# The query projection moved from the projection stage into the recurrence of a one-core transformer layer

**Profile.** How to read it: one execution, slowest core, us unless ns; L and a number is a source line. 1 busy time by engine, 2 the same in 40 slices (tenths; PEclk the granted TensorE clock), 3 DMA queues, 4 the chain that set the end, 5 groups by cost and what they waited for, 6 DMA issues and landing times. The chain is left out here.

```text
span 1774.1 us, 26428 instructions
## 1 busy us (share of the span) xinstructions
PE 1654.1 (93%) x10427; PEld 780.2 (44%) x10427; DVE 500.4 (28%) x1163; ACT 485.7 (27%) x1146; POOL 202.2 (11%) x187
## 2 busy tenths in 40 slices
PE   7999999988889799999989999958999999999996
PEld 3545664555455355555535555432333333333332
DVE  2111200766764233333213333331211111111110
ACT  2254311555643345444210010101111111111111
POOL 0000000222222000000000000010111111111112
PEclk9999999999999899999899999968999999999998
DMA  4523100310037311010291222454999999999983
GB/s 144 158 70 107 48 0 1 105 37 30 24 100 244 98 40 50 30 59 18 89 362 60 95 83 72 187 194 185 379 383 389 412 391 394 403 401 388 408 329 81
DMA packets 82932, 312.72 MB, mean 176 GB/s; under 512 B 18488, under 2 KB 42336, under 8 KB 69232
## 3 DMA queue, kind: packets, MB, share of 16 engines
q1 hardware_dynamic: 62928, 230.95, 34.2%
q10 hardware_dynamic: 7344, 54.85, 7.4%
q0 software_dynamic: 12560, 25.52, 5.6%
HBM read 278.56 MB, written 54.20 MB: 188 GB/s over the span
## 5 line engine op out<-in xcount | busy, mean ns | idle before, releaser
L2282 PE MATMUL ps<-eg,xsT 128*32 128x512 f32 x1152 | 173.5, 604 | 4.5 <-DVE hid L2229 3.2
L2282 PE MATMUL ps<-ed,hT 128*32 128x512 f32 x1152 | 169.6, 593 | 6.2 <-DMA fd<-w_expert_down 4.6
L1537 PE MATMUL ps<-wg,xt 128*128 128x512 f32 x384 | 174.0, 601 | 0.0
L2282 PE MATMUL ps<-fg,xsT 128*32 128x512 f32 x384 | 173.0, 604 | 0.0
L2282 PE MATMUL ps<-eu,xsT 128*32 128x512 f32 x1152 | 169.6, 593 | 2.4 <-DMA fu<-w_expert_up 2.3
L2282 PE MATMUL ps<-fu,xsT 128*32 128x512 f32 x384 | 169.3, 594 | 0.0
L2282 PE MATMUL ps<-fd,hT 128*32 128x512 f32 x384 | 169.3, 594 | 0.0
L2217 DVE TENSOR_TENSOR xsT<-ps,wnT 128x512 f32<-128x512 f32 x48 | 30.9, 686 | 451.5 <-PE ps L2290 451.5
L286 PE MATMUL ps<-wbuf,wide 128*128 128x512 f32 (+1 forms) x360 | 145.5, 559 | 3.3 <-DMA wbuf<-w_in 2.8
L2024 PE MATMUL ps<-wo,mgT 128*128 128x512 f32 x288 | 131.3, 611 | 7.9 <-ACT mgT L1871 5.1
L2180 ACT ACTIVATE ys<-ps,slots 128x512 f32<-128x512 f32 x48 | 30.3, 683 | 319.8 <-PE ps L2282 277.7
(11 more groups left out here) (343 smaller groups left out, 2205.7 us busy)
## 6 DMA issues: line engine op xcount, KB each, us to landing
eg<-w_expert_gate SPq DMA_DIRECT2D x23, 2048.0 KB, 20.5
eu<-w_expert_up SPq DMA_DIRECT2D x23, 2048.0 KB, 21.4
ed<-w_expert_down SPq DMA_DIRECT2D x23, 2048.0 KB, 20.0
fg<-w_expert_gate ACTq DMA_DIRECT2D x7, 2048.0 KB, 18.0
fu<-w_expert_up ACTq DMA_DIRECT2D x7, 2048.0 KB, 15.7
fd<-w_expert_down ACTq DMA_DIRECT2D x7, 2048.0 KB, 15.8
gt<-g_dram SPq DMA_DIRECT2D x9, 1024.0 KB, 5.8
wbuf<-w_in SPq DMA_DIRECT2D x7, 1024.0 KB, 7.4
```

What stands on the lines that cost most here:

```text
L1537: mm = pe.matmul(ps[2 + (n + j) % 2][:, :], x, wg[j][:, k, :], start=(k == 0), stop=(k == KC - 1))
L2282: last = pe.matmul(bank[c, :], rows[:, c], mine if q < 3 else other, start=start, stop=stop)
```

**Timings so far.**

| | before |
|---|---|
| time, median of 3 | 1774.23 us (1772.53 to 1778.59) |
| time of the profiled execution | 1775.9 us |
| its span in the profile | 1774.1 us |
| TensorE busy (share of the span) | 1654.1 us (93%) |
| VectorE, ScalarE, GpSimd busy | 28%, 27%, 11% |
| TensorE busy, 250 to 290 us (end of `project`) | 40.00 of 40 us |
| TensorE busy, 330 to 350, 450 to 470 us (`recur`) | 18.91, 17.02 of 20 us |
| VectorE, ScalarE busy, 450 to 470 us | 13.03, 9.50 of 20 us |
| TensorE busy, 610 to 630 us (`attend`) | 15.15 of 20 us, granted clock 0.79 |
| DMA share, 550 to 590 us | 0.78, 251 to 254 GB/s |

**Reference program.**

```python
# mixer_inputs: w_in projects the normed x to hq, hf, hv, hg, aq, ak, av, ga, gb
q = rms_norm(aq.reshape(*lead, ATTN_HEADS, HEAD_DIM), q_gain)
k = rms_norm(ak.reshape(*lead, KV_HEADS, HEAD_DIM), k_gain)
...
o_p, s_p = hgrn2_scan(rec_p[0], rec_p[1], rec_p[2], rec_p[3], ...)     # the recurrence, in chunks
att_p = attend(blocks(q_p), banded(k_p, k_m), banded(v_p, v_m), bias_p, valid_p, attn_sinks[l])
...
merged = jax.nn.sigmoid(ga) * branch_rec + jax.nn.sigmoid(gb) * branch_att
return h + merged @ w_out                                               # merge_branches
...
hp = moe(hp, *ffn_w)                                                    # router, experts
```

**Modification.**

- The `aq` block leaves `project`. Its weights are loaded to SBUF as `waq` (2 MB), and in each slot of `recur` TensorE gets three fillers in place of two: the output gate, the merge gate, then the queries. ScalarE copies a tile's queries out of PSUM, a DMA stores them to a DRAM tensor, and at the end of `recur` two DMAs load them all into the SBUF tile that `attend` reads; ScalarE waits for these loads in `attend`.
- In `project` the fourth weight slot lies in the token buffer, no longer in the query tile. Its first load waits until the last token tile has been transposed.
- In `attend` the load of the second tile's tokens and the store of the first tile's gates stand ahead of 34 small copies, no longer behind them.
- In `merge` eight loads of router weights and tables go from ScalarE's queue to GpSimd's.
- The blocks end without the drain of GpSimd.

```diff
@@ project
-        wslot = [wbuf[:, n, :, :] for n in range(3)] + [wide_slot]
+        wslot = [wbuf[:, n, :, :] for n in range(3)] + [xbuf[:, :, :].rearrange("p a (k n) -> p (a k) n", n=512)]
...
-                  ("akv", C_AK, 256), ("aq", C_AQ, 512)]
+                  ("akv", C_AK, 256)]
...
+                    if u == 3:
+                        sp.wait_ge(s_xt, MT + 1)
...
                 if b == 3:
+                    sp.dma_start(T.waq[:, :, :], A.w_in[0].rearrange("(k p) n -> p k n", p=P)[:, :, C_AQ:C_AQ + AH * HD]).then_inc(T.s_waq, 16)
...
@@ every stage
-        block = ctx.enter_context(nc.Block())
+        block = ctx.enter_context(nc.Block(no_gpsimd_drain=True))
@@ recur, SyncE's queue
+            def store_queries(i):
+                sp.wait_ge(s_ac, i + 1)
+                sp.dma_start(T.aq_dram[i], aqs).then_inc(s_aw, 16)
...
+            sp.wait_ge(s_aj, NT)
+            sp.wait_ge(s_aw, 16 * NT)
+            sp.dma_start(T.aq[:, 0, :], T.aq_dram[0]).then_inc(T.s_aq0, 16)
+            sp.dma_start(T.aq[:, 1:, :], T.aq_dram[1:].rearrange("t p n -> p t n")).then_inc(T.s_aq, 16)
@@ recur, ScalarE
+            def queries(i):
+                act.wait_ge(s_aj, i + 1)
+                if later(i, 1):
+                    act.wait_ge(s_aw, 16 * i)
+                act.copy(aqs, psa[:, :]).then_inc(s_ac, 1)
...
                     if l == 2 and later(i, 1):
                         scales(i - 1)
+                        queries(i - 1)
@@ recur, TensorE
+            def queries(i, b, k):
...
+                mm = pe.matmul(psa[:, :], XK(b, k), T.waq[:, k, :], start=(k == 0), stop=(k == KC - 1))
...
-                    for k in (2 * slot, 2 * slot + 1):
-                        if k < KC:
-                            hg(i, n, k)
-                        elif not final:
-                            merge_gate(i, n, k - KC, psg)
+                    for f in range(3 * slot, 3 * slot + (4 if final and slot == SLEVELS else 3)):
+                        if f < KC:
+                            hg(i, n, f)
+                        elif final or f >= 2 * KC:
+                            queries(i, n, f % KC)
+                        else:
+                            merge_gate(i, n, f - KC, psg)
@@ attend, SyncE's queue: moved up, from behind the small copies
+            load(1, 2, 0)
+            store(ST, 0)
+            with nc.allow_non_contiguous_dma(reason="small tables"):
                 for j in range(STREAMS):
                     sp.dma_start(vmn[META:META + SLEN, j, :],
...
@@ attend, ScalarE
             def square(i):
+                if isinstance(i, int):
+                    act.wait_ge(T.s_aq if i else T.s_aq0, 16)
@@ merge: from ScalarE's queue to GpSimd's
+                pool.dma_start(wr_group[:, :, :], A.w_router_group[0].rearrange("(p k) n -> p k n", k=KC)).then_inc(s_wr, 16)
...
-                act.dma_start(wr_group[:, :, :], A.w_router_group[0].rearrange("(p k) n -> p k n", k=KC)).then_inc(s_wr, 16)
...
```

More of the change, by code:

```diff
@@ L140, in project @@
         wbuf = m.sb("wbuf", [P, 3, KC // 2, 512])
-        wide_slot = T.aq[:, 4:8, :]
-        wslot = [wbuf[:, n, :, :] for n in range(3)] + [wide_slot]
+        wslot = [wbuf[:, n, :, :] for n in range(3)] + [xbuf[:, :, :].rearrange("p a (k n) -> p (a k) n", n=512)]
         eneg = m.sb("eneg", [P, 2, 512])
@@ L182, in project @@
             else:
-                jobs += [(b, kind, t, 0) for t in range(MT + 1 if kind in ("hv", "akv") else NT)]
+                jobs += [(b, kind, t, 0) for t in range(MT + 1)]
             ends.append(len(jobs))
@@ L334, in _ @@
                 r = rows(a) if kind not in ("hf", "hq") else P
-                if kind in ("hv", "akv") and a == MT:
+                if a == MT and kind in ("hv", "akv"):
                     dst = T.v if kind == "hv" else T.akv
@@ L343, in _ @@
                     act.copy(T.akv[0:r, a, :], bank[0:r, 0:256]).then_inc(s_free[j % 4], 1)
-                elif kind == "aq":
-                    act.copy(T.aq[0:r, a, :], bank[0:r, :]).then_inc(s_free[j % 4], 1)
                 else:
@@ L522, in recur @@
         z = T.mixT[:, 8, HW:]
+        aqs = T.mixT[:, 5, HW:]
+        psa = ps[6]
+        s_aj = m.sem("r_aj")
+        s_ac = m.sem("r_ac")
+        s_aw = m.sem("r_aw")
         s_xt = [m.sem(f"r_xt{n}") for n in range(2)]
@@ L540, in recur @@
                     s_s, s_sq, s_ss, s_r, s_y, s_yt, s_mx, s_out, s_zw, s_st, s_qm, s_vm, s_so, s_sn, s_sw, s_wgt, s_hg, s_he,
-                    s_sg, s_gj, s_ge, s_gs, s_gw] + s_xt
-        block = ctx.enter_context(nc.Block())
+                    s_sg, s_gj, s_ge, s_gs, s_gw, s_aj, s_ac, s_aw] + s_xt
+        block = ctx.enter_context(nc.Block(no_gpsimd_drain=True))
         def later(i, n):
@@ L583, in store @@
                 sp.dma_start(T.g_dram[i, :, 3 * 512:], gb).then_inc(s_gw, 16)
+            def store_queries(i):
+                sp.wait_ge(s_ac, i + 1)
+                sp.dma_start(T.aq_dram[i], aqs).then_inc(s_aw, 16)
             with sp.Fori(1, PT // 2) as i:
                 for u in range(2):
-                    sp.wait_ge(s_gj, 2 * i + u - 1)
+                    sp.wait_ge(s_aj, 2 * i + u - 1)
                     load_xt(2 * i + u, u)
                     store(2 * i + u - 2)
-            sp.wait_ge(s_gj, PT - 1)
+                    store_queries(2 * i + u - 2)
+            sp.wait_ge(s_aj, PT - 1)
             load_xt(ST, 0)
             store(PT - 2)
+            store_queries(PT - 2)
             sp.wait_ge(s_o, PT)
@@ L597, in _ @@
             store(PT - 1)
+            store_queries(PT - 1)
             sp.wait_ge(s_hg, NT)
             sp.dma_start(T.wg1[:, :, :], w_in[:, :, C_GB:C_GB + 512]).then_inc(T.s_wg1, 16)
+            store_queries(ST)
+            sp.wait_ge(s_aj, NT)
+            sp.wait_ge(s_aw, 16 * NT)
+            sp.dma_start(T.aq[:, 0, :], T.aq_dram[0]).then_inc(T.s_aq0, 16)
+            sp.dma_start(T.aq[:, 1:, :], T.aq_dram[1:].rearrange("t p n -> p t n")).then_inc(T.s_aq, 16)
             sp.wait_ge(s_s, PT + 1)
@@ L779, in tile @@
                     diagonal().then_inc(s_ma, 1)
+                    queries(i)
                     output_gate(i)
@@ L945, in merge_gate @@
                     mm.then_inc(s_gj, 1)
+            def queries(i, b, k):
+                if k == 0:
+                    if isinstance(i, int) and i == 0:
+                        pe.wait_ge(T.s_waq, 16)
+                    if later(i, 1):
+                        pe.wait_ge(s_ac, i)
+                mm = pe.matmul(psa[:, :], XK(b, k), T.waq[:, k, :], start=(k == 0), stop=(k == KC - 1))
+                if k == KC - 1:
+                    mm.then_inc(s_aj, 1)
             def mixed(i):
@@ L1031, in streams @@
                     pe.wait_ge(s_vm, h + 1)
+                    if h == 0:
+                        pe.wait_ge(s_ac, NT)
                     if h >= 2:
@@ L1162, in _, with store, load @@
                                  T.akv[0:META, MT, RW + k * HD:RW + (k + 1) * HD]).then_inc(s_vm, 16)
+            def store(t, number):
+                sp.wait_ge(s_gs, GJ * number + GJ)
+                sp.dma_start(T.g_dram[t, :, 0:GJ * 512], gb[:, :, :].rearrange("p j n -> p (j n)")).then_inc(s_gw, 16)
+            def load(t, number, buf):
+                sp.wait_ge(s_gj, GJ * number - GJ)
+                sp.dma_start(xt[:, buf, :], T.xn_dram[t]).then_inc(s_xt[buf], 16)
+            load(1, 2, 0)
+            store(ST, 0)
+            with nc.allow_non_contiguous_dma(reason="small tables"):
                 for j in range(STREAMS):
@@ L1175, in _ @@
                                  T.akv[j * SLEN:(j + 1) * SLEN, ST, 0:RW]).then_inc(s_out, 16)
[L1178 to L1187, removed]
             with sp.Fori(1, PT // 2) as i:
@@ L1814, in _ @@
         def _(pool):
+            with nc.allow_non_contiguous_dma(reason="router"):
+                pool.dma_start(wr_group[:, :, :], A.w_router_group[0].rearrange("(p k) n -> p k n", k=KC)).then_inc(s_wr, 16)
+                pool.dma_start(wr_expert[:, :, :], A.w_router_expert[0].rearrange("(p k) n -> p k n", k=KC)).then_inc(s_wr, 16)
+                pool.dma_start(bias[:, 0:NG], A.b_router_group[0].partition_broadcast(P)).then_inc(s_in, 16)
+                pool.dma_start(bias[:, 2 * NG:], A.b_router_expert[0].partition_broadcast(P)).then_inc(s_in, 16)
+                pool.dma_start(group[:, :], A.c_group).then_inc(s_in, 16)
+                pool.dma_start(ids[:, :], A.c_rows).then_inc(s_in, 16)
+                pool.dma_start(before_[:, :], A.c_before).then_inc(s_in, 16)
+                pool.dma_start(tokid[:, :], A.c_tokens).then_inc(s_in, 16)
             pool.wait_ge(s_mh, 1)
@@ L1840, in _ @@
                 act.dma_start(wo[:, :, cols], A.w_out[0].rearrange("(k p) n -> p k n", p=P)[:, :, cols]).then_inc(s_wo[c], 16)
-            with nc.allow_non_contiguous_dma(reason="router"):
```

(15 more changed lines are left out.)

**Estimate beforehand.** TensorE was taken to bound both stages that trade work. The terms 29 (62 − 33) + 6 + 4 + 2 − 4 = 37 us gave 1737 us, 8 in 10 within 1722 to 1757 us, with a 0.90 chance of faster.

**Outcome.** Faster: a run takes 2.2% less time than it did.

The changed kernel took 1735.41 us (median of 4; 1733.12 to 1736.96) against 1774.67 us before: 39.3 us less, a ratio of 0.9779 with a 95% interval of 0.9765 to 0.9793. The profiled execution took 1736.96 us, its span is 1735.1 us. The diff shown above is cut by one more move in the merge: ScalarE issues the first expert's three weight loads (2 MB each) after its first, second and third copies of the merge, no longer at the merge's start.

What follows compares the result with a forecast made beforehand.

Steps and rivals of the forecast that it cites:

- query work leaves the projection: Projection: leaving out nine query tiles of 6.87 us each takes 62 us off the path, as nothing else there is that long.
- it returns in the recurrence: Recurrence: a tile grows by 3 to 4 us, about 28 us over eight tiles and 5 us for the last.
- earlier gate store in attention: Attention: the 8.0 us wait is ScalarE held behind the first gate store; storing ahead of small copies counts 6 us.
- reload of the queries ahead of attention: Reloading 2.4 MB of queries puts up to 9 us of traffic ahead of attention's tables, 4 us seen by TensorE.
- router tables off ScalarE's queue: Merge's start: the 5.1 us wait is ScalarE issuing table loads before its first copy; moving them brings 4 us.
- block ends without the drain of GpSimd: Block ends: leaving out the drain brings 1 or 2 us; 2 us entered the sum.
- it never idles in this stage: Projection: TensorE never idles there, and a tile of queries takes 6.87 us.
- two savings: Recurrence, per tile: about 3.0 us of TensorE's waits for the level chain, and about 2 us of tails partly covered.

**Why the prediction was near in its sum and wrong in several of its terms.**

The main cause of the outcome is the exchange between two stages: the projection lost 62.2 us of query work, and the recurrence grew by only 39.8 us. With this move alone the kernel took 1750.92 us against 1774.34 us beside it, 23.4 of the 39.3 us. The second cause is the earlier store of the first gates: with that store put back behind the small copies the kernel took 1744.67 us, 9.3 us more than with the whole change. The rest, 6.3 us, lies between these two kernels (1750.92 and 1744.67 us), which differ only in the loads at the merge's start and in the drains at the block ends; tables, expert weights and drains put back one at a time changed the time by -1.6, +1.3 and +1.4 us, none of which these times resolve. The forecast of 1737 us lay 1.6 us from the measured 1735.41 us, but by errors that cancel; that it came so near is luck.

| step | foreseen, us | found, us |
|---|---|---|
| query work leaves the projection | -62 | -62.2 |
| it returns in the recurrence | +33 | +39.8 |
| earlier gate store in attention | -6 | -11.8 (trace), -9.3 (medians) |
| reload of the queries ahead of attention | +4 | no wait seen |
| router tables off ScalarE's queue | -4 | alone no gain; -1.4 to -4.2 together with the later expert weights (trace) |
| block ends without the drain of GpSimd | -2 | -3.9 (trace), not resolved in medians |

- **The projection: right.** TensorE was busy throughout where the query tiles stood (40.00 of 40 us from 250 to 290 us), so nine tiles of 6.87 us came off in full. That it never idles in this stage was too much said: it waited 10.5 us in the first 25 us, in both kernels.
- **The recurrence: the growth was undersized by 7 us.** The forecast let a tile grow by 3 to 4 us, from two savings. Waits of 21 us in all were to be covered, which is what happened: 21.3 us before, 1.6 us after. But this is some 2.5 us a tile, not 3.0: the forecast took a tile as 28 us long where it was 25.7, and so spread the waits over too few tiles. On top, records counted as 0.50 us busy where dense ones cost 0.43, and of that excess of 2 us a tile some 0.4 us was taken as free (28 us for eight tiles is 3.5 us each, against 6.87 - 3.0). It was not there. A slot without a wait went from 2.30 to 3.16 us, so the third filler cost the full 0.86 us. A tile thus grew by 6.87 - 2.5 = 4.4 us, as measured (25.7 to 30.1 us), and over eight tiles this makes the 7 us. The Trainium skill (Perfetto Trace Analysis, Per-instruction lifecycle) says that a matmul's end in the profile is computed, not observed; the trace agrees with it in so far as records of 612 ns on average begin 0.43 us apart (6.87 us for 16 of them in the dense stage, 0.86 us for two in a slot). A busy time that overhangs its neighbour is no slack.
- **The store: mechanism right, size too small.** ScalarE waited 10.6 us for the store, and TensorE 8.0 us behind it. Both waits are gone, and return as 10.75 and 8.12 us when the store is put back. The term of 6 us was less than TensorE's wait and left out what stood behind it: with the store put back TensorE was granted 0.50, the 1.2 GHz level, in the 5 us in which the wait ends. In the kernel before, the stretch from the transposes behind the wait to those of the next group of heads took from 613.82 to 624.43 us, 10.6 us; in the changed kernel the same stretch took from 582.13 to 590.56 us, 8.4 us, and with the store put back 10.4 us.
- **The reload: no cost seen.** It did not stand ahead of attention's tables: its two loads were issued at 517.0 and 517.4 us, within the recurrence, and landed within 9.2 us, while ScalarE first read the queries at 541.05 us. From attention's first matmul to its first scores it took 22.0 us before and 22.4 us after, and 21.4 and 22.7 us in two other kernels with the reload, so the 0.4 us is no more than what traces differ by.
- **The tables: no gain alone.** ScalarE's first copy of the merge came 9.5 us earlier than with the tables put back, but the wait of 5.1 us for it became one of 5.3 us for `w_out`. With the tables back on ScalarE's queue the kernel took 1733.83 us, not told apart from the 1735.41 us of the change. The step took the last releaser of a wait for its only one; and the move held up the next releaser, as `w_out` landed 18.7 and 26.7 us after its issue with the tables on GpSimd's queue, and 15.7 and 20.7 us with them back.
- **Tables and expert weights together.** The change also moved the first expert's weight loads behind ScalarE's first copies, and the traces show a gain only of both moves together. From the merge's first matmul to the second tile's first on `w_out`, the changed kernel took 49.7 us, 48.1 us with the tables alone put back and 50.1 us with the weights alone put back. It took 51.1 us in the kernel before and 53.9 us with the queries moved alone, where both stand at their old places: there ScalarE made its first copy only 18.9 and 21.8 us after the merge's start, and TensorE waited 5.1 and 8.1 us for it and was granted 0.51 and 0.50, the 1.2 GHz level, in the 5 us in which these waits end (1.00 at the same place of the changed kernel). The drains alone put back left the 49.7 us as they were.
- **What stays open.** The merge itself, from the start of its first matmul to that of its last, became 295.7 - 291.3 = 4.4 us shorter, and the start accounts for 1.4 us of that. The other 2.9 us lie in one stretch, from the transposes ahead of the last tile's `w_out` matmuls to the second half of these: 1151.64 to 1164.63 us before, 13.0 us, with 0.53 granted from 1153 to 1158 us, and 1114.93 to 1124.99 us after, 10.1 us, with 1.00 granted. Between kernels that do the same work there this stretch also differs from trace to trace (12.8 us with the tables put back, 10.1 us with the drains put back), so these 2.9 us are placed, but not put down to a part of the change. Nor is it shown why `w_out` landed later with the tables on GpSimd's queue.

**What to carry to other kernels.**

Work that stands in a stage where one engine never rests is worth moving into another stage only as far as that engine really waits there: here 62 us moved, about 20 us of waits took part of them, and nothing else did. Size the waits from the releaser rows and price the work from dense start-to-start times, never from the busy share. Before taking an engine's queue out of a wait, look at what would have ended that wait next, and whether the move delays it; and put a store that frees a buffer ahead of the copies that nobody waits for yet.

**What the runs showed of the hardware that was not expected.**

- The issue of one 16 KB load on ScalarE's queue, behind two loads of 2 MB, held ScalarE for 10.9 us (before), 11.2 us (tables put back) and 11.4 us (queries moved alone); a 2 MB load in the same place held it for 13.9 us (expert weights early). The eight small loads on GpSimd took 0.54 to 0.57 us each to issue.
- With the eight small loads on GpSimd's queue, the two 2 MB loads of `w_out` on ScalarE's queue landed 18.1 to 18.7 and 26.6 to 27.2 us after their issue (five traces); with the small loads behind them on ScalarE's queue 15.5 to 16.1 and 20.5 to 22.3 us (three traces).
- Taking 3.0 us of work a tile from TensorE in the recurrence shortened the tile by 0.4 us in the trace: it came back as 1.96 us of wait and as a lower clock (granted 0.50, the 1.2 GHz level, behind the wait), at which a group of 256-column fillers took 2.77 us where one took 1.46 us before the wait.
- The drain of GpSimd at a block's end showed only where GpSimd's own transfers came last: 2.6 us behind the gathers of the merge, 1.3 us behind the last scatter, and nothing at the ends ahead of attention and of the merge.
